# The order of matmul work in mixer A's rounds, and of its softmax steps, in a hybrid attention step

## The edit

TensorE's round now has one block of attention work and then both groups. In the block stand the turning of the second step of the round before, a weighing, the scores of the round's first step, the turning of the first step of the round before, the scores of the round's second step, and another weighing. On ScalarE and VectorE, mask, exponentials and normalising of each second step move into the next round. The seventh round, which has one group and one step, keeps the last second step's turning and weighing behind its group.

```
--- before.py
+++ after.py
@@ -1018,28 +1018,34 @@
                     pe.wait_ge(av_out, t // 3)
                 weigh_pair(t, probT, pt_out, av_done)
 
+            def turn_a(t):
+                if t >= 0:
+                    turn(t, prob, p_done, pt_out, pt_done)
+
             for d in range(TWOS):
                 fill = a_fill(d)
-                for t in steps_of(d):
-                    if d >= 2 and t == 2 * d:
-                        group_out_wait(pe, a_fill(d - 1)[1])
-                    logits(t)
-                for k in range(2):
-                    if d >= 1:
-                        turn(2 * d - 2 + k, prob, p_done, pt_out, pt_done)
-                    if k == 1 and d >= 1:
-
-                        pe.wait_ge(mx_done, 2 * d + 1)
-                    if k == 1 and d >= 1 and ends_pair(2 * d - 2):
-
-                        weigh_a(2 * d - 2)
-                    if k < len(fill):
-                        group(fill[k])
-                    else:
-                        gate(EARLY_GATES, 0, (0,))
-                for t in steps_of(d - 1):
-                    if t % 2 or not ends_pair(t):
-                        weigh_a(t)
+                turn_a(2 * d - 3)
+                if d >= 2:
+                    weigh_a(2 * d - 4)
+                    group_out_wait(pe, a_fill(d - 1)[1])
+                logits(2 * d)
+                turn_a(2 * d - 2)
+                if 2 * d + 1 < N_STEPS:
+                    logits(2 * d + 1)
+                if d >= 2:
+                    weigh_a(2 * d - 3)
+                group(fill[0])
+                if d == TWOS - 1:
+                    turn_a(2 * d - 1)
+                    weigh_a(2 * d - 2)
+                if d >= 1:
+
+                    pe.wait_ge(mx_done, 2 * d + 1)
+                if len(fill) == 2:
+                    group(fill[1])
+                else:
+                    gate(EARLY_GATES, 0, (0,))
+            weigh_a(N_STEPS - 2)
             gate(EARLY_GATES, 0, (1,))
             turn(N_STEPS - 1, prob, p_done, pt_out, pt_done)
             gate(EARLY_GATES, 1, (0,))
@@ -1497,19 +1503,19 @@
                         evacuate(g)
 
             for d in range(TWOS):
-                now, ago = steps_of(d), steps_of(d - 1)
-                if ago:
-                    turned(ago[0], probT, pt_done, av_done, pt_out)
-                exps(now[0])
+                if d >= 2:
+                    turned(2 * d - 3, probT, pt_done, av_done, pt_out)
+                if d >= 1:
+                    exps(2 * d - 1)
+                    turned(2 * d - 2, probT, pt_done, av_done, pt_out)
+                exps(2 * d)
                 if d == TWOS - 1:
 
                     act.activation(top[:, 0, 0:2], unity, ACT.Sigmoid)
                 filled_a(d, 0)
-                if ago:
-                    turned(ago[1], probT, pt_done, av_done, pt_out)
+                if d == TWOS - 1:
+                    turned(2 * d - 1, probT, pt_done, av_done, pt_out)
                 filled_a(d, 1)
-                if len(now) == 2:
-                    exps(now[1])
                 for g in a_fill(d):
                     if g != A_FILL[-1]:
                         unit_next(g)
@@ -2081,26 +2087,24 @@
                 dve.tensor_tensor(t["t4"], q[QUAD["b21"]], t["t2"], ALU.subtract).then_inc(t_done, 1)
 
             for d in range(TWOS):
-                now, fill_d = steps_of(d), a_fill(d)
-                if d >= 2 and ends_pair(2 * d - 3):
-                    weighed((2 * d - 3) // 3, av_done, av_out, 0, suA)
-                masked(now[0])
+                fill_d = a_fill(d)
+                if d >= 1:
+                    masked(2 * d - 1)
+                if d >= 2 and ends_pair(2 * d - 4):
+                    weighed((2 * d - 4) // 3, av_done, av_out, 0, suA)
+                masked(2 * d)
+                if d >= 1:
+                    normed(2 * d - 1)
                 if d == TWOS - 1:
                     third_moved()
                 if d >= 1:
                     for g in a_fill(d - 1):
                         unit_next(g)
-                normed(now[0])
-                for g in fill_d[0:1]:
+                normed(2 * d)
+                if d >= 2 and ends_pair(2 * d - 3):
+                    weighed((2 * d - 3) // 3, av_done, av_out, 0, suA)
+                for g in fill_d:
                     filled(g)
-                if len(now) == 2:
-                    masked(now[1])
-                if d >= 1 and ends_pair(2 * d - 2):
-                    weighed((2 * d - 2) // 3, av_done, av_out, 0, suA)
-                for g in fill_d[1:2]:
-                    filled(g)
-                if len(now) == 2:
-                    normed(now[1])
                 if d in SUM_STEPS:
                     sum_low(SUM_STEPS.index(d))
             weighed(PAIRS - 1, av_done, av_out, 0, suA)
```

## What the kernel has to compute

```
xn = RMSNorm(x);  h = xn @ w_in      # q, k, v, u of A and B, indexer, gates
# mixer A, for each query block and head
logits = where(chosen, q . k / 8, -1e30)
p = softmax(logits);  o = p @ v
ya = (o_a * silu(ua)) @ w_a_out;  yb = (o_b * silu(ub)) @ w_b_out
y = x + (sigmoid(ga) * ya + sigmoid(gb) * yb) @ w_o
```

## The kernel as it stood

| | before |
|---|---|
| median of 3 runs | 509.98 us (509.66 to 510.08) |
| profiled execution: time, span | 509.75 us, 508.0 us |
| TensorE matmul busy | 502.8 us (99%) |
| VectorE busy | 395.8 us (78%) |
| ScalarE busy | 267.4 us (53%) |
| granted TensorE clock | 1.0 |

### Its profile

The page is one execution under the profiler, slowest core; times in us unless marked ns, Lnnn a source line. Parts: engine busy times, 40 slices in busy tenths (PEclk is TensorE's granted clock), DMA queues, the critical chain, the costliest instruction groups (busy, mean ns, idle before and its releaser), DMA issues.

```text
span 508.0 us, 10530 instructions
## 1 busy us (share of the span) xinstructions
PE 502.8 (99%) x4334; PEld 473.1 (93%) x4334; DVE 395.8 (78%) x777; ACT 267.4 (53%) x461; POOL 58.9 (12%) x55
## 2 busy tenths in 40 slices
PE   8999999999999999999999999999999999999997
PEld 7889999999998889899998988999999999999997
DVE  5888678899879999666869767583888568989982
ACT  7756584344366655764343774662657544444220
POOL 2305000015034322172000000000000000000000
PEclk9999999999999999999999999999999999999999
DMA  7702416142420252023032024020223322633411
GB/s 282 273 1 66 155 54 201 34 175 84 171 85 1 56 199 84 7 79 103 24 118 91 1 98 169 2 84 1 83 85 124 119 92 89 220 113 90 139 58 64
DMA packets 15409, 50.46 MB, mean 99 GB/s; under 512 B 2337, under 2 KB 6049, under 8 KB 11777
## 3 DMA queue, kind: packets, MB, share of 16 engines
q1 hardware_dynamic: 15216, 49.49, 28.2%
q10 hardware_dynamic: 144, 0.30, 0.2%
HBM read 42.82 MB, written 6.82 MB: 98 GB/s over the span
## 4 chain that ended last, share of the span: by engine, by line
PE 94%; DVE 2%; issue 1%; DMA 1%; ACT 0%; SPq 0%; DVEq 0%
PE PS L797 43%; PE PS L1121 9%; PE PS L1090 9%; PE PS L1177 5%; PE PS L916 4%; PE PS L750 4%; PE PS L897 4%; PE PS L1001 2%; PE PS L1135 2%; PE PS L873 2%; PE PS L981 2%; PE PS L842 2%; PE PS L781 1%; PE PS L822 1%; PE PS L721 1%
## 5 line engine op out<-in xcount | busy, mean ns | idle before, releaser
L797 PE MATMUL PS<-xhi,whi 128*128 128x272 f32 x320 | 94.6, 296 | 0.0
L797 PE MATMUL PS<-xlo,whi 128*128 128x272 f32 x320 | 92.5, 289 | 0.0
L797 PE MATMUL PS<-xhi,wlo 128*128 128x272 f32 x320 | 91.9, 287 | 0.0
L797 PE MATMUL PS<-whi,xhi 128*128 128x256 f32 x256 | 73.5, 287 | 0.0
L797 PE MATMUL PS<-wlo,xhi 128*128 128x256 f32 x256 | 72.3, 283 | 0.0
L797 PE MATMUL PS<-whi,xlo 128*128 128x256 f32 x256 | 71.9, 281 | 0.0
L797 PEld LDWEIGHTS PS<-xhi,whi 128*128 128x128 f32 x320 | 60.3, 188 | 2.9 <-issue 2.3
L1649 DVE TENSOR_TENSOR wlo<-raw,whi 128x2048 fp32r<-128x2048 f32 (+1 forms) x27 | 53.1, 1968 | 10.1 <-ACT whi L1209 8.7
L797 PEld LDWEIGHTS PS<-xhi,wlo 128*128 128x128 f32 x320 | 60.3, 189 | 0.0
L797 PEld LDWEIGHTS PS<-xlo,whi 128*128 128x128 f32 x320 | 60.2, 188 | 0.0
L1209 ACT ACTIVATE whi<-raw 128x2048 fp32r<-128x2048 f32 (+1 forms) x27 | 44.7, 1654 | 19.4 <-PE PS L1121 19.4
(11 more groups left out here) (310 smaller groups left out, 1337.2 us busy)
## 6 DMA issues: line engine op xcount, KB each, us to landing
raw<-in_w_units SPq DMA_DIRECT2D x28, 1024.0 KB, 5.2
raw<-in_w_mixes SPq DMA_DIRECT2D x8, 512.0 KB, 3.4
stage<-in_x_kw_qi SPq DMA_DIRECT2D x7, 564.5 KB, 5.1
out<-vals SPq DMA_DIRECT2D x2, 1024.0 KB, 6.2
wk<-in_x_kw_qi SPq DMA_DIRECT2D x3, 544.0 KB, 4.9
out<-wk SPq DMA_DIRECT2D x12, 136.0 KB, 2.1
out<-kT SPq DMA_DIRECT2D x1, 1088.0 KB, 8.0
out<-tm SPq DMA_DIRECT2D x1, 1024.0 KB, 8.4
```

The source lines that it names most:

```text
L797: mm = pe.matmul(out, lhsT, rhs, start=(k == 0), stop=(k == 23))
```

## A guess before measuring

The prediction took TensorE, busy 83.99 of 84.00 us, as the bound. Joints of +0.84 us and -0.3 us summed to about +0.5 us, giving 510.5 us, range 509.2 to 511.9 us.

## On the chip

The kernel now needs 0.71% more time.

The changed kernel takes 513.68 us (513.55 to 514.97) against 509.86 us: a ratio of 1.0071, with a 95% interval from 1.0048 to 1.0095. The change made the kernel 3.8 us slower.

A forecast was written before the change was run, and what follows sets the result against it.

The forecast's parts named there:

- TensorE sets the pace and has no idle time to win back: From 276 to 360 us TensorE is busy 83.99 of 84.00 us; the change only reorders work, so no idle time is winnable.
- The price of a weighing ahead of a group: Rounds 2 to 6 and last gate pieces: four more joints with a weighing first, 4 x 0.21 = +0.84 us.
- The sum: Joints into groups and gate pieces, +0.84 us, less -0.3 us for vanished turning-group joints: about +0.5 us.
- The credit of 0.3 us: Six joints between a turning and a group vanish as groups run back to back, at most 0.05 us each: -0.3 us.
- some tenths once: Wait allowed at a round's second scores: TensorE arrives after roughly 3.7 us, VectorE's masks and subtraction take nearly as long.
- The slower case of the prediction: Mask a microsecond late in rounds 2 and 4, likewise round 6's last turning; with 0.5 us of joints, about 512.5 us.

## Looking back

### Why the prediction was wrong

The forecast was 510.5 us, 0.5 us above the time before, with a range from 509.2 to 511.9 us; the kernel took 513.7 us.

**Main cause.** The change makes TensorE switch more often between matmuls of different array shapes (the part of the array that a matmul uses: `64*128` for scores, `128*64` for weighings, `128*128` for turnings and groups), 41 times instead of 27 in mixer A's rounds, and it puts two new waits on TensorE. With the two waits removed, by moving casts and subtractions off the end of three rounds, the kernel took 512.2 us. TensorE was then never idle between 276 and 364 us, and mixer A's rounds still lasted 87.10 us against 84.78 us before. So 2.3 us of the 3.8 us are joints, the places where one kind of matmul follows another, and 1.5 us are waits.

**That TensorE sets the pace and has no idle time to win back** was right: 0.01 us idle in 84 us before.

**The price of a weighing ahead of a group** was right in kind and nearly in size: 0.84 us were forecast for four more such joints, and the groups and gate pieces grew by 0.95 us, which includes 0.17 us for a pair behind scores. A pair of groups takes 6.23 us behind a weighing where 3.01 + 3.02 us were taken behind turnings.

**The step that failed first: the joints inside the attention block were not priced.** The sum counted only joints into a group. But scores and weighings also lose time when a run of them is cut in two. Two steps' scores take 1.70 us together and 1.06 + 0.84 us apart, and two weighings 1.45 us together and 0.81 + 0.80 us apart. The change cuts four runs of each, which is 1.4 us where the forecast had nothing. With only a turning put between the scores of the kernel before, and nothing else changed, mixer A's rounds took 1.67 us longer; that is the cost of cut scores shown by itself, with the group behind the scores in it. No run cut the weighings alone, so their 0.6 us are read from the rows.

**The credit of 0.3 us for joints that vanish between turnings and groups** was not there. Two groups behind a turning take 6.03 us back to back (in a kernel with the first step's turning moved to the end of the block), and 3.00 + 3.02 us before, with a turning in between. Turnings and groups have the same array shape.

**The waits** were seen at the right place and sized too small: "some tenths once", allowed for in the range and not in the sum, became 0.9 us in round 2, at the scores that wait for the late mask, and 0.5 us in round 6. The estimate gave TensorE 3.7 us before it needs the mask and VectorE at least 2.4 us to make it, counted from the end of the last group. TensorE's pieces, without the wait, took 3.3 us in round 2 (a step's scores had been put at 1.2 us, though two take 1.70 us before), and VectorE's 2.7 us, with masks of 0.68 us. Above all, VectorE's subtraction did not start when the group ended: it stood behind a cast on ScalarE, which itself waits for that group, and began 1.4 us after the group's last matmul. The slower case of the prediction, about 512.5 us, named rounds 2 and 4 and the last turning. Round 4 had no wait, in round 6 it was the weighing of step 9, and the case still added only 0.5 us of joints.

Put together: 0.5 us forecast, 1.4 us for joints inside the block, 0.1 us more at the groups, 0.3 us of credit that was not there and 1.5 us of waits make the 3.8 us.

### What to carry to other kernels

On an engine that is never idle, an order costs time by itself: count the changes of array shape in a round, inside a block as well as at its ends, and price each one from two places in the trace where the same pieces stand together and apart. Moving a softmax step one round later moves its mask behind whatever ended the last round, so look for casts and copies there, on both engines, before the next block needs the mask. A busy share that stays at 99% can hide such joints; comparing the busy time of the same instructions between two kernels shows them.

### What was not expected of the hardware

A change of array shape is booked as busy TensorE: 2.4 us of additional busy time in mixer A's rounds for the same matmuls, with no entry in the list of waits. It costs about 0.2 us for a run of `64*128` matmuls that stands alone, 0.15 us for one of `128*64`, and 0.15 to 0.2 us for the `128*128` piece behind either; between transposes and groups, both `128*128`, no cost was measured. The trace has one sign of it: where the shape changes, the next piece's first weight load starts 0.07 us before the end of the last matmul, and where it stays `128*128`, 0.26 to 0.29 us before.
